# Other orders in the merge, the norms and the end of a decoder layer, and high-part products first in its second feed-forward

## Chip, cores and metric

The kernel runs on the eight cores of one Trainium2 chip, each with its own copy of the same program and its own slice of the tokens. The cores exchange nothing. The time of a run is the device time of the slowest core, in microseconds (us), and a kernel's time is the median of its runs.

## What is computed

One inference step of a decoder layer, for a prompt of 512 tokens and 8 sample tokens, model width 1024, in float32:

```python
def _half_ffn(h, g_pre, g_post, w_gate, w_up, w_down):
    u = _rms(h, g_pre)
    f = (jax.nn.silu(u @ w_gate) * (u @ w_up)) @ w_down
    return h + 0.5 * _rms(f, g_post)

def _merge(h, oa, ob, ga, gb, p_a, p_b, w_o, g_post):
    ya, yb = oa @ p_a, ob @ p_b
    m = jax.nn.sigmoid(ga) * ya + jax.nn.sigmoid(gb) * yb
    return h + _rms(m @ w_o, g_post)

hp = _half_ffn(hp, *ffn1)                       # hidden width 2816
qa, ka, va, qb, kb, vb, ga, gb = split(_rms(hp, g_mix_pre) @ w_in)
oa, ob = mixer(...)                             # windowed attention, stick-breaking attention
hp = _merge(hp, oa, ob, ga, gb, *out_w)
hp = _half_ffn(hp, *ffn2)
```

## The kernel before

**Tiling.** Each core owns 66 rows (64 prompt tokens and 2 sample tokens). FFN1 and the keys and values are computed for all 512 tokens on every core, features on the partitions; queries, gates, merge and FFN2 only for the 66 rows, rows on the output partitions and 512 columns per product.

**Two parts.** To keep float32 precision every operand is split into a high part (rounded) and a low part (the rest), and a product is three matmuls into one PSUM bank: high by high, high by low, low by high (`product`, L1456 to L1458). ScalarE makes the high parts of the weights (`hi` L628 whole, `tops` L638 in two halves), and the low parts are made by GpSimd in FFN1 (`lo`, L571) and by VectorE from there on (`low`, L983, two halves of 128x1024). A product may start when its weights' low parts are done (`wait_split`), since all three matmuls stand together.

**The weight stream.** The weights come as 1 MB chunks in a fixed order (`STREAM`): u and d for FFN1, then keys, values, queries, g0 to g7 (gates), pa, pb0, pb1, wo0 to wo3 (merge), and for FFN2 G (gate), V (up) and D (down) chunks, at its end G10, V10, D8, D9, D10. SyncE issues one DMA for each, into one of ten raw buffers, as soon as the low part of the chunk that lay there is made. The split parts have three slots (`HL = 3`): `tops` of a chunk waits until the chunk three places ahead is used up (`wait_through`), and for its own DMA (`wait_raw`).

**Order.** Each engine runs its own program in the order in which it is written out; semaphores tie them: `full` and `read` of each PSUM bank, `hi_made` and `low_made` for weights, `mt_top` for the high part of the turned m, `u2_top` and `u2_split` for the high and low part of FFN2's input, `out_sq`, `out_sum` and `root2_made` for the norms. `RESULT` fixes the bank of each result.

**FFN1.** For each block b of two hidden tiles TensorE does gate and up of tiles 2b+2 and 2b+3, then the eight down tiles `d{b}_0` to `d{b}_7` in banks 4 to 7, 4 to 7. VectorE does `gate_up` for a hidden tile (x_up, hid_hi L1048, hid_lo L1050) and adds the down tiles to f with `add_down` (L1063); tile 4 needs the bank of tile 0.

**Merge.** pa and pb give the two terms, VectorE combines them (`add_b`), TensorE turns m by halves (`turn_m`), ScalarE and VectorE split it (`top_of_m`, `low_m`), and TensorE multiplies it with wo0 to wo3 into wo_0 and wo_1. The norm takes the squares on ScalarE, their sum on VectorE, the root on ScalarE, the reciprocal on VectorE. h is turned, split, and FFN2 begins with Ug0. Between merge and turn `keep_clock` fills with 9 products of ones.

**End.** hidden tile 5 is turned between the two halves of D8 and needed by D10. D9 and D10 go by halves of the output columns, so that D_0 ends ahead of D_1.

Of the kernel before, what the change touches and what calls it, by code (L numbers as in the profile page):

```python
# [77 lines left out]
START_FILL, MERGE_FILL = 24, 9  # L78
# [131 lines left out]
def step_program(nc, w_stream, x_t, gains_in, b_bias, b_bias_s, ident_in, mask_in, bias_in, s_bias_in, ka_cache,  # L210
# [139 lines left out]
    with ctx:  # L350
# [87 lines left out]

        def piece_of(t, n):

            _, k0, k1 = PIECES[n]
            return t.rearrange("p (e k) -> p e k", e=2)[:, :, k0 * P:k1 * P]
# [179 lines left out]
        def _(act):  # L622
# [7 lines left out]
            def tops(c):  # L630
# [5 lines left out]
                for part in range(2):  # L636
# [269 lines left out]
            tops("wo2")  # L906
            top_of_m(1)
            tops("wo3")
# [17 lines left out]
            root_of_sum(1)  # L926
# [42 lines left out]
            root_of_sum(2)  # L969

        @block.vector
        def _(dve):
# [3 lines left out]
            def low(c):  # L976

                i = AT[c]
                for part in range(2):
# [56 lines left out]
            def up_part(j, g=None):  # L1036
# [11 lines left out]
                dve.tensor_copy(hid_hi[where], x)  # L1048
                drain()
                dve.tensor_tensor(hid_lo[where], x, hid_hi[where].bitcast(F32), ALU.subtract).then_inc(hid_made, 1)  # L1050

            def gate_up(j, g=None):
                gate_part(j, g)
                up_part(j, g)
# [283 lines left out]

            add_b(0)
            low("wo0")  # L1340
# [49 lines left out]
            for r in range(2):  # L1390
                low_u2(r)
            low("G1")
# [21 lines left out]
            for i in range(AT["V1"], len(STREAM)):  # L1414
# [4 lines left out]
                if ends_block(done, "G") and b:  # L1419
                    low_hidden(b - 1)  # L1420
# [731 lines left out]
```

## Time and profile before

| | us |
|---|---|
| median of 3 runs | 652.76 |
| lowest, highest | 650.18, 653.13 |
| the profiled execution | 652.81 |
| its span, slowest core (core 3) | 651.0 |
| spans of the eight cores | 645.6 to 651.0 |
| busy on core 3: TensorE, VectorE, ScalarE, GpSimd | 634.2, 402.6, 284.0, 177.9 |
| HBM read | 107.32 MB |

The span is the time from the first to the last instruction of the core. Idle time of an engine is put down to the instruction that released it. Stages on core 3: FFN1 to about 345, keys, values and attention to 524, with the gates from 482, merge to 545, norm and turn to 549, FFN2 from there, its last products until 645.

### The profile page before, as it was taken

What the parts mean: (1) busy time and instruction counts of PE and PEld (TensorE: products, weight loads), DVE (VectorE), ACT (ScalarE), POOL (GpSimd) and SP (SyncE); (2) the same over time, 40 slices, a digit from 0 to 9 for tenths busy, and PEclk for the clock granted to TensorE, in tenths of its full rate; (3) what the DMA queues carried; (4) which work ended last, traced back from release to release, by engine and by line L of the source; (5) the groups of instructions that cost most, each with busy time, mean ns of one, the idle gap of its engine ahead of it and who ended that gap; (6) DMA issues with size and microseconds to landing.
All of it is one profiled execution on the core that took longest, in us unless ns stands there. A gap on an engine that the chain in (4) does not pass through costs nothing.

```text
span 651.0 us, 8696 instructions; the slowest of 8 cores (645.6 to 651.0 us)
## 1 busy us (share of the span) xinstructions
PE 634.2 (97%) x3566; PEld 510.6 (78%) x3566; DVE 402.6 (62%) x533; ACT 284.0 (44%) x344; POOL 177.9 (27%) x88
## 2 busy tenths in 40 slices
PE   8989999999999999999999999999999998999995
PEld 7778888887878788787889999999996654656573
DVE  5684242426262636353554499866769788899885
ACT  5732121131221212121211663584486667877783
POOL 0172535256353544444452410010410000000000
PEclk9989999999999999999999999999999999999999
DMA  7723232494413132222321132362499999999970
GB/s 200 209 73 122 73 121 71 144 317 180 130 65 129 66 113 82 100 94 86 109 72 62 68 124 95 113 212 73 147 310 268 325 342 333 344 346 343 331 277 17
DMA packets 20803, 108.83 MB, mean 167 GB/s; under 512 B 3584, under 2 KB 6658, under 8 KB 8666
## 3 DMA queue, kind: packets, MB, share of 16 engines
q1 hardware_dynamic: 19836, 105.50, 48.7%
q0 software_dynamic: 640, 2.10, 1.2%
q10 hardware_dynamic: 288, 0.68, 0.4%
q8 instruction: 28, 0.46, 0.3%
q14 instruction: 11, 0.09, 0.0%
HBM read 107.32 MB, written 0.95 MB: 166 GB/s over the span
## 4 chain that ended last, share of the span: by engine, by line
PE 84%; DVE 9%; DMA 3%; SPq 1%; ACT 1%; issue 1%; DVEq 1%
PE bank L1456 27%; PE bank L1458 26%; PE bank L1457 26%; DVE hid_lo L1050 3%; DMA raw<-w_stream 3%; DVE w_lo L983 2%; SPq L501 1%; DVE x_up L1045 1%; DVE x_up L1040 1%; PE bank L1697 1%; PE bank L1582 1%; DVE f L1063 1%; DVE rinv L1026 1%; SPq L504 0%; DVEq L974 0%
## 5 line engine op out<-in xcount | busy, mean ns | idle before, releaser
L571 POOL TENSOR_TENSOR w_lo<-raw,w_hi 128x1024 fp32r<-128x1024 f32 x64 | 158.8, 2504 | 202.1 <-ACT w_hi L628 202.1
L1456 PE MATMUL bank<-u_hi,w_hi 128*128 128x512 f32 (+2 forms) x464 | 167.9, 362 | 3.0 <-DVE sg L1033 2.4
L1457 PE MATMUL bank<-u_lo,w_hi 128*128 128x512 f32 (+2 forms) x464 | 166.7, 359 | 0.0
L1458 PE MATMUL bank<-u_hi,w_lo 128*128 128x512 f32 (+2 forms) x464 | 166.6, 359 | 0.0
L628 ACT ACTIVATE w_hi<-raw 128x2048 fp32r<-128x2048 f32 x34 | 65.3, 1921 | 191.9 <-PE bank L1458 121.1
L983 DVE TENSOR_TENSOR w_lo<-raw,w_hi 128x1024 fp32r<-128x1024 f32 x88 | 103.3, 1218 | 16.0 <-ACT w_hi L638 15.8
L638 ACT ACTIVATE w_hi<-raw 128x1024 fp32r<-128x1024 f32 x88 | 88.2, 1055 | 35.3 <-PE bank L1458 35.1
L1456 PEld LDWEIGHTS bank<-u_hi,w_hi 128*128 128x128 f32 x464 | 87.9, 189 | 17.1 <-issue 3.4
L1457 PEld LDWEIGHTS bank<-u_lo,w_hi 128*128 128x128 f32 x464 | 88.1, 190 | 12.8
L1458 PEld LDWEIGHTS bank<-u_hi,w_lo 128*128 128x128 f32 x464 | 88.0, 190 | 12.7
L1456 PE MATMUL bank<-hid_hi,w_hi 128*128 128x512 f32 (+1 forms) x192 | 72.1, 376 | 1.4 <-DVE f L1063 1.4
L1040 DVE TENSOR_TENSOR x_up<-bank,rinv 128x512 f32<-128x512 f32 (+1 forms) x24 | 15.5, 646 | 90.3 <-PE bank L1458 90.3
L1458 PE MATMUL bank<-hid_hi,w_lo 128*128 128x512 f32 (+1 forms) x192 | 71.3, 372 | 0.0
L1457 PE MATMUL bank<-hid_lo,w_hi 128*128 128x512 f32 (+1 forms) x192 | 71.3, 372 | 0.0
L1456 PE MATMUL bank<-w_hi,u_hi 128*128 128x256 f32 (+2 forms) x200 | 66.6, 333 | 0.9 <-DVE u_lo L1380 0.9
L1458 PE MATMUL bank<-w_hi,u_lo 128*128 128x256 f32 (+2 forms) x200 | 66.1, 330 | 0.0
L1457 PE MATMUL bank<-w_lo,u_hi 128*128 128x256 f32 (+2 forms) x200 | 65.9, 330 | 0.0
L1063 DVE TENSOR_TENSOR f<-f,bank 128x512 f32<-128x512 f32 (+1 forms) x80 | 50.3, 657 | 24.6 <-PE bank L1458 24.3
L1033 DVE TENSOR_TENSOR sg<-bank,rinv 128x512 f32<-128x512 f32 (+1 forms) x24 | 15.5, 646 | 57.6 <-PE bank L1458 57.5
L1050 DVE TENSOR_TENSOR hid_lo<-x_up,hid_hi 128x512 fp32r<-128x512 f32 (+1 forms) x24 | 44.3, 1845 | 1.8
L685 ACT ACTIVATE sg<-sg 128x512 f32<-128x512 f32 (+1 forms) x24 | 14.2, 592 | 68.3 <-DVE sg L1033 68.3
L1456 PEld LDWEIGHTS bank<-hid_hi,w_hi 128*128 128x128 f32 x192 | 36.2, 188 | 10.0 <-DVE f L1063 3.9
(255 smaller groups left out, 829.8 us busy)
## 6 DMA issues: line engine op xcount, KB each, us to landing
raw<-w_stream SPq DMA_DIRECT2D x78, 1024.0 KB, 10.5
raw_lane<-w_stream SPq DMA_DIRECT2D x5, 1024.0 KB, 17.9
raw_value<-w_stream SPq DMA_DIRECT2D x4, 1024.0 KB, 20.7
raw_late<-w_stream SPq DMA_DIRECT2D x3, 1024.0 KB, 19.4
raw_last<-w_stream SPq DMA_DIRECT2D x3, 1024.0 KB, 21.3
h<-x_t SPq DMA_DIRECT2D x3, 512.0 KB, 9.4
raw<-w_stream SPq DMA_DIRECT2D x6, 256.0 KB, 10.7
raw_once<-w_stream SPq DMA_DIRECT2D x1, 1024.0 KB, 10.4
```

What stands on the lines that cost most here:

```text
L571: done = pool.tensor_tensor(w_lo[:, i % HL, cols], w_raw(STREAM[i])[:, cols], w_hi[:, i % HL, cols].bitcast(F32), ALU.subtract)
L628: act.activation(w_hi[:, i % HL, :], w_raw(STREAM[i]), ACT.Copy).then_inc(hi_made, 1)
L638: act.activation(w_hi[:, i % HL, cols], w_raw(c)[:, cols], ACT.Copy).then_inc(hi_made, 1)
L685: act.activation(x, x, ACT.Silu).then_inc(sg_made, 1)
L983: dve.tensor_tensor(w_lo[:, i % HL, cols], w_raw(c)[:, cols], w_hi[:, i % HL, cols].bitcast(F32), ALU.subtract).then_inc(low_made, 1)
L1033: dve.tensor_tensor(x, bank_of(result)[:, 0:x.shape[1]], rinv[:, columns(g)], ALU.mult).then_inc(read_of(result), 1)
L1040: dve.tensor_tensor(x, bank_of(result)[:, 0:x.shape[1]], rinv[:, columns(g)], ALU.mult).then_inc(read_of(result), 1)
L1050: dve.tensor_tensor(hid_lo[where], x, hid_hi[where].bitcast(F32), ALU.subtract).then_inc(hid_made, 1)
L1063: dve.tensor_tensor(f[:, t, at], f[:, t, at], src, ALU.add).then_inc(read_of(result), 1)
L1456: pe.matmul(out, a_hi, x_hi, start=first, stop=False)
L1457: pe.matmul(out, a_hi, x_lo, start=False, stop=False)
L1458: return pe.matmul(out, a_lo, x_hi, start=False, stop=last)
```

## The change

It moves instructions on four engines and changes two small computations.

- FFN1, VectorE: `gate_up` of tile 2b+3 takes a `meanwhile`, which does `add_down` of `d{b}_0` between hid_hi and hid_lo.
- Gates, TensorE: `scores_a` goes to the middle of the second half of gate 0.
- Merge, TensorE: `turn_m(0)` comes three products later. The wo products go by chunk and column half in `merge_part`, which uses the new `tops_first`: the high by high products of the part, then (for wo0) the high by low ones of the weights, then the low part of m, each group with its own wait. Merge, ScalarE and VectorE: `tops` and `low` of pb1, wo0, wo2, wo3 and G0 by halves around `o_b`, `add_b`, `top_of_m` and `low_m`.
- Norms: the first half's sum of squares becomes the bias of the root (`SITE`), which takes the second half's sum as its input. The factor 0.5 of the last norm goes into the root (4.0), and the doubling pass over `gain_rows` falls away.
- Turn: one and four `keep_clock` products behind the two transposes of h.
- FFN2, TensorE: gate and up chunks of 512 columns go by `first_up_part`, high by high first, then the low part of the input, then the low part of the weights.
- End: ScalarE makes the top of D10 ahead of `turned_hidden(5)`; VectorE makes the low parts of D9 and D10 by halves around `hidden(5)` and `low_hidden(5)`.

```diff
-START_FILL, MERGE_FILL = 24, 9
+START_FILL, MERGE_FILL, TURN_FILLS = 24, 9, (1, 4)
+SITE = (1.0, 4.0)
...
-            tops("pb1")
+            tops("pb1", (0,))
             wait_read(act, "so_b")
             act.activation(o_b_hi[:], o_b[:], ACT.Copy).then_inc(o_top, 1)
+            tops("pb1", (1,))
...
             tops("wo2")
+            tops("wo3", (0,))
             top_of_m(1)
-            tops("wo3")
+            tops("wo3", (1,))
...
-            def root_of_sum(count):
-                act.wait_ge(out_sum, count)
-                act.activation(stat[0:M, 25:26], stat[0:M, 24:25], ACT.Sqrt, bias=eps[0:M, 0:1],
-                               scale=1.0 / D).then_inc(root2_made, 1)
+            def root_of_sum(site):
+                act.wait_ge(out_sum, site + 1)
+                act.wait_ge(out_sq, 3 * site + 2)
+                act.activation(stat[0:M, 25:26], stat[0:M, 23:24], ACT.Sqrt, bias=stat[0:M, 24:25],
+                               scale=SITE[site] / D).then_inc(root2_made, 1)
...
+                if b != UPS - 1:
+                    tops(STREAM[i])
                 if STREAM[i] == f"D{BLK - 1}":
                     turned_hidden(UPS - 1)
-                if b != UPS - 1:
-                    tops(STREAM[i])
...
-                gate_up(2 * b + 3)
-                for t in range(KD):
+                gate_up(2 * b + 3, meanwhile=lambda: add_down(f"d{b}_0", 0, slice(None), first=b == 0))
+                for t in range(1, KD):
                     add_down(f"d{b}_{t}", t, slice(None), first=b == 0)
...
+            low("wo0", (0,))
             add_b(0)
-            low("wo0")
+            low("wo0", (1,))
             low_m(0)
             low("wo1")
             add_b(1)
-            low("wo2")
+            low("wo2", (0,))
             low_m(1)
+            low("wo2", (1,))
+            low("wo3")
+            low("G0", (0,))
             dve.wait_ge(gain_rows_ready, 16)
-            dve.tensor_scalar(gain_rows[:, 1, :], gain_rows[:, 1, :], 0.5, None, ALU.mult)
-            for c in ("wo3", "G0"):
-                low(c)
...
-                dve.wait_ge(out_sq, 3 * site + 2)
-                dve.tensor_tensor(stat[0:M, 24:25], stat[0:M, 22:23], stat[0:M, 23:24], ALU.add).then_inc(out_sum, 1)
+                dve.wait_ge(out_sq, 3 * site + 1)
+                dve.tensor_scalar(stat[0:M, 24:25], stat[0:M, 22:23], SITE[site] / D, SITE[site] * EPS, ALU.mult,
+                                  ALU.add).then_inc(out_sum, 1)
...
+                if b == UPS - 1:
+                    low(STREAM[i], (0,))
                 if b == UPS - 1 and ends_block(done, "G"):
                     hidden(b)
                 if b == UPS - 1 and ends_block(done, "V"):
                     low_hidden(b)
...
                 if b == UPS - 1:
-                    low(STREAM[i])
+                    low(STREAM[i], (1,))
...
+            def tops_first(result, chunk, kw, cols, x_hi, x_lo, k0, first, last, wait_x, low_early=False):
+                top, low = parts(chunk, kw)
+                out = begin(result) if first else bank_of(result)
+                out = out[0:M, 0:cols.stop - cols.start]
+                wait_top(pe, chunk)
+                for k in range(kw):
+                    pe.matmul(out, x_hi[:, k0 + k, :], top[:, k, cols], start=first and k == 0, stop=False)
...
+                if low_early:
+                    with_low(False)
+                wait_x()
+                for k in range(kw):
+                    mm = pe.matmul(out, x_lo[:, k0 + k, :], top[:, k, cols], start=False,
+                                   stop=last and low_early and k == kw - 1)
+                if not low_early:
+                    mm = with_low(last)
...
-            scores_a(0)
-            scores_a(1)
-            gate_part(0, 1)
+            gate_part(0, 1, between=all_scores_a)
...
+            merge_part(0, 0)
+            merge_part(0, 1)
+            merge_part(1, 0)
             turn_m(1)
+            merge_part(1, 1)
+            for c in (2, 3):
+                merge_part(c, 0)
+                merge_part(c, 1)
...
                 turn_rows(f"ot_{r}", h_o[:, r * N:(r + 1) * N], 4)
+                keep_clock(bank_of("mt_0"), TURN_FILLS[r])
...
+            def first_up_part(chunk, result, e):
+                if result == "Ug0":
+                    pe.wait_ge(u2_top, e + 1)
+                mm = tops_first(result, chunk, 4, slice(0, N), u2_hi, u2_lo, 4 * e, e == 0, e == 1,
+                                lambda: pe.wait_ge(u2_split, e + 1))
```

VectorE at the end of `gate_up(2b+3)` in FFN1, before (f is the sum of the down tiles, hid_hi and hid_lo the parts of the hidden tile):

```order
L1045 TENSOR_TENSOR x_up<-x_up,sg 128x512 [waits sg_made]
L1048 CAST hid_hi<-x_up 128x512
L1050 TENSOR_TENSOR hid_lo<-x_up,hid_hi 128x512
L1063 TENSOR_TENSOR f<-f,bank 128x512 [waits full4]
L1063 TENSOR_TENSOR f<-f,bank 128x512 [waits full5]
```

The same place now:

```order
L1056 TENSOR_TENSOR x_up<-x_up,sg 128x512 [waits sg_made]
L1059 CAST hid_hi<-x_up 128x512
L1076 TENSOR_TENSOR f<-f,bank 128x512 [waits full4]
L1063 TENSOR_TENSOR hid_lo<-x_up,hid_hi 128x512
L1076 TENSOR_TENSOR f<-f,bank 128x512 [waits full5]
```

The add of bank 4 (down tile 0) has moved ahead of hid_lo.

TensorE at the first wo products of the merge, before (mt_hi and mt_lo are the parts of the turned m):

```order
L1458 MATMUL bank<-w_hi,o_b_lo 66x512
L1456 MATMUL bank<-w_hi,mt_hi 66x512 [waits read0,low_made,read6]
L1457 MATMUL bank<-w_lo,mt_hi 66x512
L1458 MATMUL bank<-w_hi,mt_lo 66x512
L1456 MATMUL bank<-w_hi,mt_hi 66x512
```

The same place now:

```order
L1477 MATMUL bank<-w_hi,o_b_lo 66x512
L1851 MATMUL bank<-w_hi,mt_hi 66x512 [waits hi_made,read0,mt_top]
L1851 MATMUL bank<-w_hi,mt_hi 66x512
L1856 MATMUL bank<-w_lo,mt_hi 66x512 [waits low_made]
L1856 MATMUL bank<-w_lo,mt_hi 66x512
L1864 MATMUL bank<-w_hi,mt_lo 66x512 [waits read6]
```

One wait ahead of everything has become three, each ahead of the products that need it.

ScalarE at the end of FFN2, before (raw_value is the buffer of D10, hid_hi of 128x132 the last hidden tile):

```order
L638 ACTIVATE w_hi<-raw 128x1024 [waits raw_in1,full6]
L638 ACTIVATE w_hi<-raw 128x1024
L951 ACTIVATE hid_hi_127<-bank 128x132 [waits full1]
L638 ACTIVATE w_hi<-raw_value 128x1024 [waits raw_in8,full7]
L638 ACTIVATE w_hi<-raw_value 128x1024
```

The same place now:

```order
L645 ACTIVATE w_hi<-raw 128x1024 [waits raw_in1,full6]
L645 ACTIVATE w_hi<-raw 128x1024
L645 ACTIVATE w_hi<-raw_value 128x1024 [waits raw_in8,full7]
L645 ACTIVATE w_hi<-raw_value 128x1024
L962 ACTIVATE hid_hi_127<-bank 128x132 [waits full1]
```

The top of D10 now stands ahead of the last hid_hi.

## Rows read from the trace of the kernel before

**Rows 1.** Cores: span and mean granted clock of TensorE.

```profile
core 3: 651.0 us, clock 0.994
core 4: 645.6 us, clock 0.998
core 5: 650.6 us, clock 0.995
```

**Rows 2.** Waits of TensorE, core 3: us in total, times, longest.

```profile
PE bank L1456 <- DVE sg L1033: 2.4, 1, 2.4
PE bank L1456 <- DVE f L1063: 1.4, 6, 0.4
PE bank L1456 <- DVE mt_lo L1336: 1.0, 2, 0.8
```

**Rows 3.** Stages: us, busy of five engines, TensorE clock, DMA share, GB/s.

```profile
480.00:524.00 44.00, 43.46 (x431) 30.64 (x429) 35.49 (x66) 32.08 (x46) 0.67 (x2) 1.00 1.01 305
524.00:545.00 21.00, 18.52 (x85) 10.30 (x83) 18.82 (x22) 12.64 (x16) 0.00 (x0) 1.00 0.99 338
...
550.00:554.00 4.00, 4.00 (x12) 2.19 (x11) 4.00 (x4) 2.73 (x5) 0.00 (x0) 0.57 1.01 342
554.00:628.00 74.00, 74.00 (x334) 44.20 (x333) 65.91 (x63) 58.68 (x64) 0.00 (x0) 1.00 0.99 341
```

**Rows 4.** Timeline of FFN1: start, duration, engine, instruction, [idle before <-releaser].

```profile
92.71 0.69 DVE L1050 TENSOR_TENSOR hid_lo<-x_up,hid_hi 128x512 fp32r<-128x512 f32 x1
...
98.81 0.69 DVE L1063 TENSOR_TENSOR f<-f,bank 128x512 f32<-128x512 f32 x1 [0.67 <-PE bank L1458]
...
131.45 0.69 DVE L1063 TENSOR_TENSOR f<-f,bank 128x512 f32<-128x512 f32 x1 [0.68 <-PE bank L1458]
...
157.93 2.40 POOL L571 TENSOR_TENSOR w_lo<-raw,w_hi 128x1024 fp32r<-128x1024 f32 x1 [5.66 <-ACT w_hi L628]
...
157.98 2.90 DVE L1050 TENSOR_TENSOR hid_lo<-x_up,hid_hi 128x512 fp32r<-128x512 f32 x1
...
160.81 3.11 DVE L1063 TENSOR_TENSOR f<-f,bank 128x512 f32<-128x512 f32 x5
...
161.54 0.50 PE L1456 MATMUL bank<-hid_hi,w_hi 128*128 128x512 f32 x1 [0.20 <-DVE f L1063]
...
330.51 0.69 DVE L1063 TENSOR_TENSOR f<-f,bank 128x512 f32<-128x512 f32 x1 [0.67 <-PE bank L1458]
```

**Rows 5.** Timeline of TensorE in gate 0: the first product of `scores_a`.

```profile
489.98 0.86 PE L1761 MATMUL bank<-k_a,q_a 64*64 64x384 f32 x4 [0.54 <-DVE q_a L1176]
```

**Rows 6.** Timeline of TensorE in the merge, with the fills behind it.

```profile
531.48 0.45 PE L1456 MATMUL bank<-w_hi,mt_hi 128*66 128x512 f32 x1 [0.77 <-DVE mt_lo L1336]
...
540.61 0.45 PE L1456 MATMUL bank<-w_hi,mt_hi 128*66 128x512 f32 x1 [1.28 <-DVE w_lo L983]
...
544.81 2.17 PE L1502 MATMUL bank<-ones 128*128 128x128 f32 x18
```

**Rows 7.** Timeline of TensorE: the first product of FFN2.

```profile
549.44 0.45 PE L1456 MATMUL bank<-w_hi,u_hi 128*66 128x512 f32 x1 [0.87 <-DVE u_lo L1380]
```

**Rows 8.** Timeline of the end, three engines: the work on D10.

```profile
637.01 0.28 ACT L951 ACTIVATE hid_hi<-bank 128x132 fp32r<-128x132 f32 x1 [1.92 <-PE bank L1648]
637.18 2.00 ACT L638 ACTIVATE w_hi<-raw_value 128x1024 fp32r<-128x1024 f32 x2
...
638.19 0.28 DVE L1411 TENSOR_TENSOR hid_lo<-bank,hid_hi 128x132 fp32r<-128x132 f32 x1
638.39 2.35 DVE L983 TENSOR_TENSOR w_lo<-raw_value,w_hi 128x1024 fp32r<-128x1024 f32 x2
...
640.89 0.41 PE L1456 MATMUL bank<-w_hi,hid_hi 128*66 128x512 f32 x1 [0.96 <-DVE w_lo L983]
```

**Rows 9.** D10's DMA: its issue, and the us from issue to landing.

```profile
610.74 0.33 SPq L493 DMA_DIRECT2D raw_value<-w_stream  x1
...
raw_value<-w_stream SPq DMA_DIRECT2D x1, 1024.0 KB, 23.1
```

More of the change, by code:

```diff
@@ L437, in wait_low, with wait_top @@
                 eng.wait_ge(low_made, 2 * (i - TAIL0) + 2)
+        def wait_top(eng, chunk):
+            eng.wait_ge(hi_made, TAIL0 - PIECED + 2 * (AT[chunk] - TAIL0) + 2)
         def piece_of(t, n):
@@ L628, in hi, with tops @@
                 act.activation(w_hi[:, i % HL, :], w_raw(STREAM[i]), ACT.Copy).then_inc(hi_made, 1)
-            def tops(c):
+            def tops(c, halves=range(2)):
                 i = AT[c]
@@ L635, in tops @@
                 wait_raw(act, c)
-                for part in range(2):
+                for part in halves:
                     cols = slice(part * CH // 2, (part + 1) * CH // 2)
@@ L968, in _ @@
             squares(("D_0", "D_1"))
-            root_of_sum(2)
+            root_of_sum(1)
         @block.vector
@@ L974, in drain, with low @@
                 dve.drain()
-            def low(c):
+            def low(c, halves=range(2)):
                 i = AT[c]
-                for part in range(2):
+                for part in halves:
                     cols = slice(part * CH // 2, (part + 1) * CH // 2)
@@ L1391, in _ @@
                 low_u2(r)
+            low("G0", (1,))
             low("G1")
@@ L1818, in last_pair, with with_low @@
                     for e, chunk in enumerate(pair):
-                        if between and r == 1 and e == 1:
-                            between()
                         if awaited and r == 0 and e == 1:
                             wait_read(pe, awaited)
-                        rows_part(results, chunk, 2, x_hi, x_lo, k0 + 2 * e, first and e == 0, e == 1, only=r)
+                        rows_part(results, chunk, 2, x_hi, x_lo, k0 + 2 * e, first and e == 0, e == 1, only=r,
+                                  between=between if (r, e) == (1, 1) else None)
+            def tops_first(result, chunk, kw, cols, x_hi, x_lo, k0, first, last, wait_x, low_early=False):
[5 more added lines that the diff above has]
+                    pe.matmul(out, x_hi[:, k0 + k, :], top[:, k, cols], start=first and k == 0, stop=False)
+                def with_low(end_here):
+                    wait_split(chunk)
+                    for k in range(kw):
+                        mm = pe.matmul(out, x_hi[:, k0 + k, :], low[:, k, cols], start=False,
+                                       stop=end_here and k == kw - 1)
+                    return mm
+                if low_early:
+                    with_low(False)
+                wait_x()
+                for k in range(kw):
+                    mm = pe.matmul(out, x_lo[:, k0 + k, :], top[:, k, cols], start=False,
+                                   stop=last and low_early and k == kw - 1)
+                if not low_early:
+                    mm = with_low(last)
+                if last:
+                    end(mm, result)
+                return mm
             def gate_part(c, e, between=None):
@@ L1933, in _, with merge_part @@
             last_pair(("pb_0", "pb_1"), ("pb0", "pb1"), o_b_hi, o_b_lo, 0, first=True, between=lambda: turn_m(0))
-            wait_read(pe, "mt_0")
-            rows_part(("wo_0", "wo_1"), "wo0", 2, mt_hi, mt_lo, 0, True, False)
-            rows_part(("wo_0", "wo_1"), "wo1", 2, mt_hi, mt_lo, 2, False, False, only=0)
+            def merge_part(c, r):
+                if r == 0 and c % 2 == 0:
+                    pe.wait_ge(mt_top, c // 2 + 1)
+                mm = tops_first(f"wo_{r}", f"wo{c}", 2, slice(r * N, (r + 1) * N), mt_hi, mt_lo, 2 * c, c == 0, c == 3,
+                                lambda: wait_read(pe, f"mt_{c // 2}"), low_early=c == 0)
+                if r and c < 3:
+                    mm.then_inc(part_used, 1)
+            merge_part(0, 0)
+            merge_part(0, 1)
+            merge_part(1, 0)
             turn_m(1)
-            rows_part(("wo_0", "wo_1"), "wo1", 2, mt_hi, mt_lo, 2, False, False, only=1)
-            wait_read(pe, "mt_1")
-            last_pair(("wo_0", "wo_1"), ("wo2", "wo3"), mt_hi, mt_lo, 4)
+            merge_part(1, 1)
+            for c in (2, 3):
+                merge_part(c, 0)
+                merge_part(c, 1)
             keep_clock(bank_of("mt_0"), MERGE_FILL)
```

20 lines of the change are left out of this document (15 added, 5 removed).

## Prediction

> **What bounds the kernel now.** I read the cores first. The profiled execution took 652.81 us, with a span of 651.0 on core 3 and 1.8 around it; the shown median is 652.76, so the sum is made against 652.8. Core 4 does the same work in 645.6 [rows 1]. What core 3 has besides is a wait of 2.4 us for the first gate tile (the weights of the start landed late) [rows 2], a stretch at the start of FFN1 with a lower clock, and another at 550. Then the waits of TensorE: it is busy 97% of the span, and what it waits for is VectorE, in three places, the down products of FFN1, the merge [rows 2], and the last weight chunk [rows 8]. The stage table adds the two facts that decide this case. From 550 to 554 the granted clock is 0.57, so TensorE ran mostly at 1.2 GHz instead of 2.4. And in every stage shown, 480 to 628, the DMA engines are busy 99 to 101% of the time, at about 340 GB/s from 524 on, while nobody waits for DMA [rows 3]. So the end of the kernel has two limits close to each other: TensorE, which needs a chunk of 1.05 MB every 12 instructions of 0.23 us (2.8 us), and the stream, which brings one every 3.1 us (1.05 MB at 341 GB/s). The stream lives on a lead that it built up earlier. How much is left of that lead caps what this change can give.
>
> **FFN1: the moved accumulation.** In the loop over down blocks the DVE add of tile 0 (`add_down`, L1063) now stands ahead of `hid_lo` (L1050). At 157.98 `hid_lo` starts 0.05 us after GpSimd's w_lo product and takes 2.90 us; at 92.71, with GpSimd idle, the same instruction took 0.69 [rows 4]. The first of the five adds then starts at 160.81, and TensorE, which needs that bank for tile 4, starts only at 161.54 with "DVE f" named. Undisturbed, a block takes 131.45 - 98.81 = 32.64 us; the six after that take 330.51 - 131.45 = 199.06, which is 3.22 more than 6 x 32.64 [rows 4]. In the new order the add (one operand in PSUM) runs at 158.0 to 158.6, tile 0 being complete by then: its six instructions of 0.23 began 24 of them ahead of 161.2, at 155.7. `hid_lo` then asks at 158.6, still within GpSimd's first half (157.93 + 2.40 = 160.33), and ends as before at about 160.9. The next add ends at 161.5; its bank is wanted at 162.5 (tile 4 was due at 161.2, tile 5 comes six instructions later). All nine loops get the new order, six of them stall today: gain 3.2, at worst 0.
> Here a rule of the Trainium skill bears on the case (SBUF — State Buffer, "SBUF: two separate sides"): VectorE and GpSimd share one port pair as an exclusive lock, taken for a whole instruction, also by a VectorE operation with two SBUF inputs, while one that reads PSUM does not need it. By that rule the moved add is free. The trace agrees: the five adds beside GpSimd's second half took 3.11 us, 0.62 each.
>
> **Gate 0 and the scores.** `scores_a` moves into the second half of gate 0, behind its first six products. They cover the wait of 0.54 us for q_a [rows 5] and then some restart time: gain 0.6. The score chain starts 0.5 later on VectorE; its next consumer on TensorE comes after gate 1, so this is hidden, though g3's low part then has only about 0.3 to spare.
>
> **Merge.** Its stalls today are 1.0 for mt_lo in two waits [rows 2], of which 0.77 at the first wo product, and 1.28 for the low part of wo3 [rows 6]; 2.3 in all, and some 0.05 for each restart. New: turn_m(0) comes three products later (m_made is there), the first products need only the top of m and the weights' tops. VectorE loses the 0.6 us doubling of gain_rows and does half of wo0 before the adds. Working it through with the same durations, TensorE enters the wo products at 530.2 instead of 531.48, waits about 0.25 for m_made(2), finds each low part about ready, and finishes near 542.0 instead of 544.81: gain 2.3 to 2.8, I take 2.5. If wo2 and wo3 still come late, 1.3.
>
> **Norms.** The sum of the two halves' squares becomes a bias made early. VectorE's path there was one small add, then `fo`, then the reciprocal; `fo` remains, so each site gives only 0.1, not the root's 0.3.
>
> **Turn to FFN2.** The wait for u_lo was 0.87 [rows 7]. Four fills now stand behind the second transpose; 18 such instructions (9 fills) took 2.17 [rows 6], so four take 0.96, as long as the wait: no gain, no loss. One fill between the transposes fits in the wait for h_o. The clock: 4 us at 0.57 cost 4.00 x 0.43 = 1.7 us [rows 3]. With fills in place of idling I expect that gone; if not, 0. Core 4 has a mean clock of 0.998 today against core 3's 0.994 [rows 1], so there is little there to win.
>
> **High parts first in gate and up.** Same number of matmuls, same operands, only low parts wanted 1.8 us (8 x 0.23) later. Nothing waits there today, so by itself 0; it makes late chunks cheaper.
>
> **The end.** TensorE waits 0.96 for D10's low part [rows 8]. Making D10's top ahead of hid_hi, and D9's low part in halves around `hidden(5)`, gives 1.1 if D10 has landed.
>
> **The cap.** In front of the end the gains after 480 would be 0.6 + 2.5 + 0.1 + 1.7 + 1.1 = 6.0 on core 3. But D10's DMA was issued at 610.74 and landed 23.1 later, at 633.8, and ScalarE took it up at 637.18 [rows 8, 9]: a lead of 3.3 us. With the DMA engines full, landing does not move when TensorE gets faster; only what happens before the stream is saturated (before 480 [rows 3]) moves it, which is the 3.2 of FFN1. From landing, in the new order on ScalarE and VectorE: two halves of top 2.00, hid_hi 0.28, its low part 0.28, the second half of w_lo 1.18, and some 0.2 of hand-offs = 3.95. Note that hid_hi now stands behind a chunk that may not be there; this costs 0.6 just when D10 is late. So D10 can start at 633.8 + 3.95 = 637.8 instead of 640.89 [rows 8]: of the 6.0, 3.1 count, and 2.9 become waits for DMA. Sum: 3.2 + 3.1 + 0.1 (last norm) = 6.4; 652.8 - 6.4 = **646.4 us**. The slowest core should again be one with a late start; another core, ahead by 4 or 5 us, does not set the time.
> The skill's same page, in its table of paths ("A bandwidth-pool intuition that's wrong"), gives about 358 GB/s between HBM and one core. At that rate the last 25 chunks would land 25 x (3.08 - 2.93) = 3.7 us earlier, an estimate from that page, and the cap would vanish. The trace shows 341 with the engines 99% busy, so I stay with the cap; the rule is what rival A would need.
>
> **Rivals.**
> A, no cap: the stream speeds up or its lead is larger than the landing row says. Then 3.2 + 6.0 + 0.1 = 9.3: 643.5. For it: no DMA wait appears today. Against: 341 GB/s at 99% [rows 3] and a lead of only 3.3 [rows 8, 9]. Chance 0.10.
> B, the change does not do what it says in FFN1: hid_lo and the adds still make the bank late, because GpSimd's phase moves along. Then 3.1 + 0.1: 649.6, on the edge of no difference. Against: the add only needs a bank that is full at 157.3 (155.7 + 1.4 and its tail). Chance 0.12.
> C, slower: `hid_lo`, asking at 158.6 and not next to GpSimd's start, is passed over and gets through only after the second half (160.33 + 2.40 = 162.7). It ends at 163.3, the next add at 163.9, TensorE starts tile 5 at 164.0 instead of 162.5. Six blocks x 1.45 = 8.7 of new stall against the 3.2 of old; with the 3.2 behind, 652.8 + 8.7 - 3.2 - 3.2 = 655.1. It decides once hid_lo ends later than 161.9. For it: 2.90 us shows that it can be held for a whole instruction. Against: today GpSimd's halves give way between them. Chance 0.03.
> By the skill's rule the one who holds the lock keeps it for one instruction, which speaks against C.
> D, the start: cores differ by up to 5 us through late first weights; a milder draw gives 644, a worse one 648, with the same mechanism. This widens the forecast, whose chance is 0.75.
>
> **How the numbers follow.** Forecast 0.75 at 646.4, with its own range 644 to 648.5. The range for 8 in 10 takes in D and B and leaves out A's lower half and C: 643.8 to 649.6. Measurements of this kernel can tell about 0.5% (3.3 us) from no change. Faster by more: all of the forecast, A and a part of B, 0.86. Within: most of B and a poor draw, 0.11. Slower: C, 0.03.
>
> **What would show each step.** FFN1: blocks 32.64 us apart throughout, no wait of TensorE for f, hid_lo still near 2.3. Merge: wo products end 2.5 us earlier against the gates. Clock 1.00 on core 3 in the first 5 us of FFN2. The cap: ScalarE's tops of the last chunks wait for "DMA raw", TensorE has short waits in the last five chunks and one near 1 us before D10, while its landing has moved by 3.2 only. If D10 is taken up long after landing, the cap is wrong; if the blocks of FFN1 stay at 33.15, the first term is.

## The result, and the profile after

| | before | after |
|---|---|---|
| median, us | 652.8 (650.18 to 653.13) | 645.62 (644.91 to 645.99) |
| ratio, 95% interval | | 0.9894 (0.987 to 0.9919) |
| span of the slowest core | 651.0 (core 3) | 643.8 (core 0) |
| spans of the eight cores | 645.6 to 651.0 | 638.5 to 643.8 |

The changed kernel is 7.2 us faster, 0.8 more than forecast. Runs in which one die worked at a lower clock are left out, here and below. The slowest core is another one than before, so I first looked at what each has at its start.

The waits of TensorE on core 0 after the change (us in total, times, longest); they answer to [rows 2]:

```profile
PE bank L1475 <- DVE sg L1044: 1.8, 1, 1.8
PE bank L1475 <- DVE w_lo L994: 1.6, 3, 0.6
PE bank L1475 <- DVE hid_lo L1428: 1.3, 2, 0.8
...
PE bank L1667 <- DVE h_o L1384: 0.4, 1, 0.4
PE bank L1667 <- DVE m_tok L1344: 0.4, 1, 0.4
```

The waits for `f` and `mt_lo` are gone. New are waits for `w_lo` and `hid_lo`, and the timeline of TensorE says where they stand, all in the last 30 us:

```profile
614.50 0.45 PE L1475 MATMUL bank<-w_hi,hid_hi 128*66 128x512 f32 x1 [0.46 <-DVE hid_lo L1428]
...
617.92 0.42 PE L1475 MATMUL bank<-w_hi,hid_hi 128*66 128x512 f32 x1 [0.41 <-DVE w_lo L994]
...
621.53 0.33 PE L1475 MATMUL bank<-w_hi,u_hi 128*66 128x256 f32 x1 [0.62 <-DVE w_lo L994]
...
628.49 0.44 PE L1475 MATMUL bank<-w_hi,hid_hi 128*66 128x512 f32 x1 [0.81 <-DVE hid_lo L1428]
...
633.71 0.41 PE L1475 MATMUL bank<-w_hi,hid_hi 128*66 128x512 f32 x1 [0.57 <-DVE w_lo L994]
```

That is 2.87 us (the prediction expected 2.9 of waits for DMA). The releaser named is VectorE, but it is not the cause: VectorE had been held up by a chunk whose high part ScalarE could only make when its transfer had landed. For the last three waits ScalarE's timeline shows it. The chunk behind 621.53 is the one taken up at 618.01, that behind 628.49 the one at 624.64, that behind 633.71 the one at 629.57. The first two waits go back in the same way to the chunks that ScalarE took up at 610.64 and 614.32, after 1.18 and 0.82 us of waiting for DMA.

```profile
618.01 2.01 ACT L645 ACTIVATE w_hi<-raw 128x1024 fp32r<-128x1024 f32 x2 [1.68 <-DMA raw<-w_stream]
620.51 2.01 ACT L645 ACTIVATE w_hi<-raw_late 128x1024 fp32r<-128x1024 f32 x2 [0.48 <-DMA raw_late<-w_stream]
624.64 2.01 ACT L645 ACTIVATE w_hi<-raw_last 128x1024 fp32r<-128x1024 f32 x2 [2.12 <-DMA raw_last<-w_stream]
...
629.57 2.01 ACT L645 ACTIVATE w_hi<-raw_value 128x1024 fp32r<-128x1024 f32 x2 [0.39 <-DMA raw_value<-w_stream]
631.48 0.26 ACT L962 ACTIVATE hid_hi<-bank 128x132 fp32r<-128x132 f32 x1
```

Before, ScalarE took D10 up 3.3 us after it had landed [rows 8, 9]. Now it waits 0.39 and starts 0.1 after the landing. D10's issue and its time to landing (629.5), as in [rows 9]:

```profile
601.27 0.33 SPq L500 DMA_DIRECT2D raw_value<-w_stream  x1
...
raw_value<-w_stream SPq DMA_DIRECT2D x1, 1024.0 KB, 28.2
```

The stages of core 0 (us, busy of the five engines, TensorE's clock, DMA share, GB/s), which answer to [rows 3]:

```profile
480.00:524.00 44.00, 44.00 (x414) 28.76 (x413) 37.71 (x70) 29.44 (x43) 0.67 (x2) 1.00 1.01 310
524.00:545.00 21.00, 20.25 (x110) 12.98 (x109) 18.27 (x26) 18.15 (x27) 0.00 (x0) 1.00 0.99 334
545.00:550.00 5.00, 5.00 (x23) 2.99 (x22) 4.91 (x6) 4.55 (x6) 0.00 (x0) 1.00 1.00 336
550.00:554.00 4.00, 4.00 (x19) 2.32 (x17) 4.00 (x4) 4.00 (x5) 0.00 (x0) 1.00 0.99 344
554.00:620.00 66.00, 65.13 (x293) 38.48 (x292) 56.46 (x54) 48.06 (x53) 0.00 (x0) 1.00 1.00 338
```

The merge stage is busy 20.25 of 21 us instead of 18.52, the clock stays at 2.4 GHz (1.00), and the stream is as full and as fast as before. The timeline of VectorE in FFN1 (the last two rows of the first block, then the second block's start):

```profile
98.29 0.69 DVE L1076 TENSOR_TENSOR f<-f,bank 128x512 f32<-128x512 f32 x1 [0.67 <-PE bank L1477]
99.65 0.69 DVE L1076 TENSOR_TENSOR f<-f,bank 128x512 f32<-128x512 f32 x1 [0.67 <-PE bank L1477]
...
155.94 0.68 DVE L1076 TENSOR_TENSOR f<-f,bank 128x512 f32<-128x512 f32 x1
156.71 2.28 DVE L1063 TENSOR_TENSOR hid_lo<-x_up,hid_hi 128x512 fp32r<-128x512 f32 x1
158.92 2.62 DVE L1076 TENSOR_TENSOR f<-f,bank 128x512 f32<-128x512 f32 x4
```

`hid_lo` is still held up beside GpSimd (2.28 instead of 0.69), but one add stands ahead of it and nobody waits.

**One measure for all cores.** The last add of FFN1's first block is in every kernel here; call its start A (99.65 in the rows above; 101.53 on core 3 before, the row below, from VectorE's timeline). What lies ahead of A is the draw of the start.

```profile
101.53 0.69 DVE L1063 TENSOR_TENSOR f<-f,bank 128x512 f32<-128x512 f32 x1 [0.67 <-PE bank L1458]
```

I read A, the first transpose of `h_o` (H), D10's landing (L: issue plus time to landing) and the end of the span (E) on each core of each profile. The medians of eight cores, with the lowest and highest of the last column:

| kernel | A to H | A to L | L to E | A to E |
|---|---|---|---|---|
| before | 446.4 | 532.8 | 16.6 | 549.4 (548.1 to 550.3) |
| after | 439.4 | 529.5 | 14.3 | 543.7 (541.0 to 544.5) |

Before, L to E ran from 15.4 to 18.3, as chance had it: the landing did not set the end. After, it is 14.2 to 14.5 on all eight cores: each core ends a fixed time after its last weights have landed. From A on the change brings 5.7 us in the median; the other 1.5 of the 7.2 is the draw of the start between the two slowest cores (A at 101.53 and 99.65, 1.9 us) less the scatter of the landings.

### The profile page after: what moved, and what is told of

It reads as the page before. It is cut to its first block, busy times and chain, and to the rows that moved or that the text cites. A ratio compares the mean times of both kernels' runs of the same rounds, so it can differ in the third digit from the quotient of the medians.

```text
span 643.8 us, 8712 instructions; the slowest of 8 cores (638.5 to 643.8 us)
## 1 busy us (share of the span) xinstructions
PE 631.5 (98%) x3576; PEld 510.6 (79%) x3576; DVE 397.6 (62%) x532; ACT 283.6 (44%) x344; POOL 178.0 (28%) x88
## 4 chain that ended last, share of the span: by engine, by line
PE 78%; DMA 11%; DVE 7%; SPq 2%; ACT 1%; DVEq 1%; issue 0%; ACTq 0%
PE bank L1475 24%; PE bank L1477 24%; PE bank L1476 24%; DVE w_lo L994 5%; DMA raw_last<-w_stream 5%; DMA raw_late<-w_stream 4%; DMA raw<-w_stream 2%; SPq L508 1%; SPq L511 1%; PE bank L1716 1%; PE bank L1601 1%; DVE rinv L1037 1%; ACT w_hi L645 0%; PE bank L1667 0%; DVEq L985 0%
## 5 line engine op out<-in xcount | busy, mean ns | idle before, releaser
L692 ACT ACTIVATE sg<-sg 128x512 f32<-128x512 f32 (+1 forms) x24 | 14.2, 593 | 68.2 <-DVE sg L1044 68.2
L1063 DVE TENSOR_TENSOR hid_lo<-x_up,hid_hi 128x512 fp32r<-128x512 f32 (+1 forms) x24 | 40.6, 1692 | 1.9
L1477 PEld LDWEIGHTS bank<-hid_hi,w_lo 128*128 128x128 f32 x192 | 36.2, 188 | 6.3
L1476 PEld LDWEIGHTS bank<-hid_lo,w_hi 128*128 128x128 f32 x192 | 36.2, 188 | 6.2
L1475 PE MATMUL bank<-w_hi,u_hi 128*128 128x256 f32 (+1 forms) x120 | 34.6, 288 | 0.6 <-DVE w_lo L994 0.6
```

What stands on the lines that cost most here:

```text
L692: act.activation(x, x, ACT.Silu).then_inc(sg_made, 1)
L1475: pe.matmul(out, a_hi, x_hi, start=first, stop=False)
L1476: pe.matmul(out, a_hi, x_lo, start=False, stop=False)
L1477: return pe.matmul(out, a_lo, x_hi, start=False, stop=last)
```

## The experiments

The runs came in three groups of four, each group on one chip beside the kernel before. The time of a run hangs on the worst start of eight cores, and chips differ (the kernel before: 652.2, 653.1 and 655.4), so the ratio is given, and the distances from A decide where tenths matter. The times in the expectations are counted from the 645.6 of the result; on another chip the ratio is the thing to compare. Each run has one profile, and the median over its cores moves too: the changed kernel itself has an A to E of 543.7 in the table above and 545.6 in e9, where four cores lost 2 to 4 us ahead of H.

| run | median, us | ratio to before | A to H | A to L | L to E | A to E |
|---|---|---|---|---|---|---|
| e1 | 649.4 | 0.9963 (0.9941 to 0.9985) | 442.8 | 529.1 | 16.3 | 545.3 (544.8 to 549.7) |
| e2 | 649.3 | 0.9955 (0.9935 to 0.9975) | 442.5 | 533.2 | 14.1 | 547.4 (543.8 to 549.6) |
| e3 | 643.7 | 0.9866 (0.9832 to 0.99) | 439.4 | 505.9 | 34.5 | 540.3 (540.2 to 542.5) |
| e4 | 652.1 | 0.9994 (0.9974 to 1.0014) | 445.9 | 513.4 | 35.2 | 548.1 (547.9 to 550.3) |
| e5 | 648.4 | 0.9929 (0.9906 to 0.9952) | 441.8 | 529.7 | 14.4 | 544.1 (542.3 to 546.5) |
| e6 | 647.2 | 0.9912 (0.9892 to 0.9932) | 439.8 | 531.2 | 14.3 | 545.8 (542.7 to 546.4) |
| e7 | 648.4 | 0.9925 (0.9905 to 0.9945) | 439.8 | 530.3 | 14.6 | 544.9 (542.4 to 547.3) |
| e8 | 646.4 | 0.991 (0.9888 to 0.9932) | 439.4 | 530.3 | 14.1 | 544.4 (541.8 to 545.5) |
| e9 | 649.7 | 0.9905 (0.9883 to 0.9927) | 440.8 | 531.3 | 14.3 | 545.6 (541.8 to 548.1) |
| e10 | 648.4 | 0.9892 (0.9868 to 0.9917) | 439.4 | 531.6 | 12.9 | 544.7 (541.9 to 546.3) |
| e11 | 647.5 | 0.9882 (0.9847 to 0.9917) | 442.1 | 508.9 | 34.2 | 543.0 (542.3 to 545.8) |
| e12 | 649.3 | 0.9899 (0.988 to 0.9919) | 439.6 | 530.0 | 14.0 | 544.6 (543.0 to 550.4) |

**e1, the FFN1 move alone.** The kernel before, with

```diff
-                gate_up(2 * b + 3)
-                for t in range(KD):
+                gate_up(2 * b + 3, meanwhile=lambda: add_down(f"d{b}_0", 0, slice(None), first=b == 0))
+                for t in range(1, KD):
```

> The kernel before with the FFN1 move alone (the add of tile 0 ahead of hid_lo); everything behind is the old order. Theory: six blocks of FFN1 each lose 0.54 us of stall on VectorE and GpSimd's shared port, 3.2 in all, and since this lies ahead of the stretch in which the DMA engines are full, TensorE and the stream both move forward: 652.8 - 3.2 = 649.6 us, with the blocks 32.64 apart throughout and no wait of TensorE for f. Rival: the blocks are really faster for another reason (a milder start draw), then 652.8 and blocks of 33.15 from the second on. Rival: the stream does not move with FFN1, then D10's landing stays at about 633.8 and DMA waits of ScalarE appear near the end although TensorE's old order gives nothing there.

652.2 became 649.4; "no wait for f" holds. A to H fell by 3.6 and A to L by 3.7 in the median. To the turn of m, which both have in the same place, undisturbed cores took 427.3 before and 424.1 now: 3.2. So the term is right, and the landing moves with it: what is won ahead of the full stream moves the stream.

**e2, the changed kernel without it.**

> The changed kernel with FFN1 as it was before. Theory of the cap (the end is set by the landing of D10's weights plus 4.2 us): FFN1's 3.2 moves both the arithmetic and the stream, so all of it is lost: 645.6 + 3.2 = 648.8 us, and the waits of ScalarE for raw chunks stay as they are (some 2 to 4 us of DMA waits shown for TensorE's chain). Rival, no cap: also 648.8, but with DMA waits gone. Rival, the gain of FFN1 is partly absorbed behind because the stream is saturated before FFN1's gain reaches it: 645.6 to 647.

649.3. The waits for `f` are back as in [rows 2], here in the list of waits of its core 0:

```profile
PE bank L1475 <- DVE f L1076: 1.4, 6, 0.4
```

Against the changed kernel, A to H rises by 3.1, A to L by 3.7 and A to E by 3.7, and L to E stays (14.1 and 14.3): the end follows the landing, and the landing follows FFN1. The 3.1 is the size to trust; the 3.7 have the scatter of the landings in them. The rival that said the gain would be absorbed falls.

**e3 and e4, half the bytes.** In the changed kernel and in the kernel before:

```diff
-                sp.dma_start(w_raw(STREAM[n]), w_stream[n]).then_inc(raw_in[RAW_AT[n]], 16)
+                part = slice(0, CH // 2 if n >= AT["G0"] and RAW_AT[:n].count(RAW_AT[n]) > (RAW_AT[n] == 6) else CH)
+                sp.dma_start(w_raw(STREAM[n])[:, part], w_stream[n][:, part]).then_inc(raw_in[RAW_AT[n]], 16)
```

> The changed kernel, but 30 of the last 33 weight chunks (G0 on) load only their first half of 0.52 MB; the other half keeps what was in the buffer, so the products of the second feed-forward use partly old weights. All instructions of TensorE, ScalarE and VectorE stay. Theory of the cap: the chunks land long before they are wanted, D10 starts at what TensorE and VectorE allow: 540.8 (first product) + 91.45 (what the kernel before took from there to D10) - 1.7 (clock) - 1.0 (end) = 629.5 instead of 633.7, so 645.6 - 4.2 = 641.4 us, and no engine waits for DMA. Rival, no cap (the short waits of the last five chunks come from VectorE and ScalarE's own order): 645.6 us, TensorE's waits for w_lo and hid_lo unchanged.

> The kernel before with the same 30 chunks loaded by half, so again the second feed-forward uses partly old weights. Theory: in the kernel before the stream had a lead of 3.3 us at D10 and nobody waited for it, so 652.8 us (within 0.3), with the fall of the clock at 550 to 554 still there. Rival: full DMA engines slow the other engines by themselves (their accesses to SBUF), then halving the traffic gives time here too, 650 or less, and part of what the thinned changed kernel gains is that and not the cap.

The kernel before does not care: 652.1 against 652.2, and A to E covers the same 548 to 550. Its median is 1.3 lower (548.1 against 549.4), mostly because the clock fell on two cores instead of four: on the cores where it did not fall, H to E is 102.0 to 102.2 in both. The changed kernel does care: A to E falls from 543.7 to 540.3, and seven of the eight cores lie between 540.2 and 540.5 (the eighth lost 2.3 ahead of H, where the loads are still full). In the profile of the result the lowest is 541.0. These are all waits of TensorE on core 0 of e3:

```profile
PE bank L1476 <- DVE sg L1045: 2.2, 1, 2.2
PE bank L1476 <- DVE w_lo L1014: 1.3, 1, 1.3
PE bank L1522 <- DVE ones L1006: 1.1, 1, 1.1
PE bank L1668 <- DVE h_o L1385: 0.4, 1, 0.4
PE bank L1668 <- DVE m_tok L1345: 0.3, 1, 0.3
```

The first three belong to the start. None is left behind the turn of `h_o`, and in its stages the DMA engines are no longer full:

```profile
554.00:620.00 66.00, 66.00 (x299) 39.33 (x297) 60.29 (x57) 51.18 (x57) 0.00 (x0) 1.00 0.58 190
620.00:640.00 20.00, 16.80 (x100) 11.96 (x98) 14.14 (x19) 11.53 (x18) 0.00 (x0) 0.98 0.00 1
```

So the cap is shown: 3.4 us in the median core. Without it the change would bring 549.4 - 540.3 = 9.1 in the median and not 5.7; counted from e4, with fewer falls of the clock, it is 548.1 - 540.3 = 7.8. The time, 643.7, missed my 641.4, because the slowest core had a late start (A at 101.97 on core 0), which I had not allowed for.

**e5 and e11, the old merge.** The changed kernel with the merge's old order on the three engines, shown for TensorE (e11: with the thinned loads of e3 as well):

```diff
-            merge_part(0, 0)
-            merge_part(0, 1)
-            merge_part(1, 0)
+            wait_read(pe, "mt_0")
+            rows_part(("wo_0", "wo_1"), "wo0", 2, mt_hi, mt_lo, 0, True, False)
+            rows_part(("wo_0", "wo_1"), "wo1", 2, mt_hi, mt_lo, 2, False, False, only=0)
             turn_m(1)
-            merge_part(1, 1)
...
+            rows_part(("wo_0", "wo_1"), "wo1", 2, mt_hi, mt_lo, 2, False, False, only=1)
+            wait_read(pe, "mt_1")
+            last_pair(("wo_0", "wo_1"), ("wo2", "wo3"), mt_hi, mt_lo, 4)
```

> The changed kernel with the merge in its old order (products of wo0 to wo3, their tops and low parts as before), all else changed. The new merge brought 2.7 us ahead of the second feed-forward. Theory of the cap: without the stream the changed kernel takes 643.7 (the thinned one); 2.7 more on TensorE gives 646.4, which is above the 645.6 that the stream allows, so 646.4 us, that is 0.8 of the 2.7 shows and 1.9 is absorbed; the DMA waits of ScalarE at the end shrink by as much. Rival, every stall counts where it stands: 645.6 + 2.7 = 648.3 us.

> The changed kernel with the merge in its old order and 30 of the last 33 weight chunks loaded only by half (the second feed-forward uses partly old weights). It stands to the thinned changed kernel as the run with the old merge stands to the changed kernel. Theory of the cap: without the stream's limit the merge shows in full: from FFN1's first block to the end 540.25 + 2.7 = 542.9 us on an undisturbed core, while with full loads it made only 0.75 on the mean of the cores; time 643.7 + 2.7 = 646.4. Rival, the merge is worth little in itself: 541.0 and 644.5.

At H the old merge costs 2.4 (e5) and 2.7 (e11) in the median, 2.1 between the undisturbed cores of the two thinned kernels (441.4 and 439.35). At the end it costs 543.0 - 540.3 = 2.7 with thin loads (2.1 between the fastest cores) and 544.1 - 543.7 = 0.4 with full ones. The merge's gain is real, and the stream swallows most of it. The 0.4 is smaller than the scatter between two profiles of one kernel (543.7 and 545.6), so it says that little is left, not how much; e6, e7 and e8, with the new merge on the same chip as e5, end no earlier after A (545.8, 544.9, 544.4) than e5 (544.1). Three cores of e5 (0, 3 and 5) end 100.9 us after H, as the cores of the thinned kernels do, so there TensorE's own work is the limit as well, which is what the theory said of this kernel. The timed result alone could not say so: 0.9929 against 0.9894 of the changed kernel looks like 2.3 us, nearer to the rival. But the profiled run's slowest core had A at 102.8, the intervals overlap, and the eight cores again end 14.4 after their landing (one 16.3). I take the cores' distances for the verdict, and would not stake it on the clock time.

**e6, no fills at the turn.**

```diff
-START_FILL, MERGE_FILL, TURN_FILLS = 24, 9, (1, 4)
+START_FILL, MERGE_FILL, TURN_FILLS = 24, 9, (0, 0)
```

> The changed kernel without the fills of the turn to FFN2 (none behind the first transpose, none behind the second). If the fills keep the clock, the granted clock in the first 5 us of FFN2 is again near 0.6 on cores where it is 1.00 now, 1.7 us of time lost there; theory of the cap: this is absorbed by the waits for DMA (1.9 us of slack), so 645.6 us, within 0.4. Rival: clock falls and the loss shows in full, 647.3. Rival: the clock stays at 1.00 (then the new order of the merge, not the fills, kept it), 645.6 with unchanged DMA waits.

The clock stays at 1.00 on all eight cores. First a core of the kernel before, then a core of e6, both in 545 to 550:

```profile
545.00:550.00 5.00, 4.13 (x14) 2.39 (x15) 4.63 (x7) 4.08 (x7) 0.00 (x0) 0.66 1.03 341
```

```profile
545.00:550.00 5.00, 5.00 (x24) 2.92 (x23) 4.91 (x7) 4.56 (x5) 0.00 (x0) 1.00 1.03 321
```

In the kernel before, four of eight cores fall to the lower clock between 545 and 555, in e1 and e4 (old merge, no fills) two of eight each, at about the same place; in e5 and e11 (old merge, fills) none of sixteen, in e6 (new merge, no fills) none of eight. So each part alone seems to keep it. For the new merge alone that rests on the eight cores of one profile: with 8 falls in 24 cores, eight without a fall would come by luck once in 25 times. Ahead of the fall TensorE was busy 18.5 of the 21 us from 524 to 545 on core 3 [rows 3]; core 4 was busy 17.5 and kept its clock, so the busy time alone does not tell which core falls. The fills cost a little: without them the first product came 1.46 us after H on core 1 (539.29 to 540.75), with them 1.82 on core 0 (538.94 to 540.76). Under the cap neither counts.

**e7, hid_hi ahead of D10's top (shown for ScalarE, VectorE likewise); e8, with a late gain row.**

```diff
-                if b != UPS - 1:
-                    tops(STREAM[i])
                 if STREAM[i] == f"D{BLK - 1}":
                     turned_hidden(UPS - 1)
+                if b != UPS - 1:
+                    tops(STREAM[i])
```

> The changed kernel, but hid_hi and its low part stand ahead of D10's top and low part again on ScalarE and VectorE. Theory of the cap: on the path from D10's landing to its first product stand now two tops of 1.0, hid_hi 0.28, its low part 0.28, the second low half 1.2 and hand-offs, 4.2 in all; hid_hi and its low part can run while the chunk is under way, so the path becomes about 3.6 and the time 645.6 - 0.6 = 645.0 us; TensorE's wait for hid_lo (0.8 before D9's second half) goes too. Rival, TensorE is the bound at the end: the old place of hid_hi is worth nothing or costs the 0.5 to 1.0 us that the order of before paid at D10, 645.6 to 646.6.

> The run before (hid_hi first), and in addition the second half of gain_rows (264 KB, which only the final norm needs) is loaded behind the last weight chunk and not ahead of pb1. Theory of the cap: 264 KB fewer ahead of the last weights at 340 GB/s are 0.78 us of earlier landing, so 645.0 - 0.8 = 644.2 us, close to the 643.7 of the kernel with thinned loads. Rival, landing is not set by the full stream: 645.0, unchanged against the run before.

The expectation for e7 was wrong. L to E did not shrink by 0.6; it is 14.6 instead of 14.3. ScalarE's timeline on core 3, where D10 had landed at 632.0, shows why:

```profile
632.74 0.28 ACT L962 ACTIVATE hid_hi<-bank 128x132 fp32r<-128x132 f32 x1 [1.13 <-PE bank L1667]
632.92 2.00 ACT L645 ACTIVATE w_hi<-raw_value 128x1024 fp32r<-128x1024 f32 x2
```

ScalarE stood before the transpose of the hidden block with a chunk ready behind it. I had counted 0.6 for two instructions and left out the wait of the first. The note in the prediction (0.6 lost when D10 is late) has the same gap. The old place pays only when D10 lands after hid_hi is made: on cores 1 and 5 of e8 ScalarE still waited for D10 behind hid_hi, and L to E is 13.7 and 13.8, against 13.9 to 14.0 on seven cores of e12, which has the new order and the same late gain row. On the other cores it runs up to 14.6. So the runs show no net gain of either order. e8, with the second gain row loaded last, came to 646.4, but its landing did not come earlier (A to L 530.3, as in e7); this is no evidence for the gain row.

**e9, the changed kernel again; e12, the late gain row alone; e10, with D9's products first.**

```diff
-            last_pair(("D_0", "D_1"), (f"D{BLK - 2}", f"D{BLK - 1}"), hid_hi2, hid_lo2, 2 * (BLK - 2),
-                      awaited=f"hh{UPS - 1}")
+            rows_part(("D_0", "D_1"), f"D{BLK - 2}", 2, hid_hi2, hid_lo2, 2 * (BLK - 2), False, False)
+            wait_read(pe, f"hh{UPS - 1}")
+            rows_part(("D_0", "D_1"), f"D{BLK - 1}", 2, hid_hi2, hid_lo2, 2 * (BLK - 1), False, True)
```

> The changed kernel itself again, as the base for the three others on the same chip. Theory of the cap: on every core the end comes 14.2 to 14.5 us behind the landing of D10's weights, and the distance from the last add of FFN1's first block to the end is 541 to 546 us, not the 540.2 to 540.5 that seven of the eight cores of the thinned kernel have. 645.6 us, or up to 1 more if this chip starts later. Rival, TensorE bounds some cores: these show 540.3 and a landing more than 15 us ahead of the end.

> The changed kernel with the late second gain row alone. 270 KB at 341 GB/s are 0.79 us: theory of the cap, D10 lands 0.8 earlier against FFN1's first block (529.0 becomes 528.2) and the time falls by 0.8, 644.8 us if the changed kernel gives 645.6 here. Rival, the loads of the last stretch are paced by the buffers that come free and not by bytes: landing and time unchanged.

> The changed kernel with two edits against the cap: the second gain row (264 KB, needed by the last norm alone) is loaded behind the last weight chunk, and the last pair runs D9's twelve products first and D10's twelve behind (before: six of D9, six of D10, six of D9, six of D10). From D10's landing the path is then 4.2 + 12 products of 0.23 + the tail, 1.4 us less than 14.3, so about 12.9; TensorE's waits ahead of D10 stay. With the landing 0.8 earlier: up to 0.6 + 0.8 = 1.4 us faster than the changed kernel, about 644.2 us. Rival, the tail needs the first half's sum early (its squares and its product under the gain now have only six products to run beside): the second edit gives nothing or loses up to 0.5; then 644.8 to 645.6.

e9 repeats the ratio of the result (0.9905) on a chip where the kernel before is 2.6 us slower than on the first, and all eight cores end 14.0 to 14.4 after the landing. Its time, 649.7, and its longest A to E, 548.1, lie above what was expected: four of the cores were 2 to 4 us late at H. The list of ScalarE's waits in 500 to 525 on the worst, core 2, says why:

```profile
ACT w_hi L645 <- DMA raw<-w_stream: 8.6, 3, 3.6
```

A second stretch, the attention's last products, is thus on some cores also at the stream's limit. It is no effect of the change: in the kernel before, ScalarE waited 2.1 to 3.0 us for a chunk near 518 on five of the eight cores (0, 1, 5, 6 and 7).

e12: A to L is 530.0 against 531.3, but on cores not late at H it is 529.8 against 529.1, so whether 270 KB fewer move the landing stays open; the scatter between cores (527.7 to 536.5) is larger than 0.8. e8 and e10, with the same late row, did not land earlier either. e10: L to E fell by 1.4, as expected, with no loss in the tail; but e12, with the late row alone, already has 0.3 of it (14.0), so 1.1 belongs to the order of the products, and why the late row gives 0.3 there is open. The time, 648.4 against 649.7, points the same way, but the intervals overlap and A to E gained only 0.9. It may be the best of these kernels; it is not shown to beat the changed one.

## Why the prediction was right, and where not

The forecast was made on core 3: A 101.53, landing 532.31 - 3.2 later, 3.95 to D10's first product, 10.11 to the end (651.0 - 640.89), 0.1 off for the last norm, 1.8 around. What core 0 had: A 99.65, landing 529.82 later, 4.24, 10.09. The sum was 0.8 too high, and four differences make it up: -1.9 from the start, +0.7 from the landing, +0.3 from the path behind it, and +0.1 because the last norm's gain does not show there. So the closeness is in part luck: with core 3's start and all else as measured, the time would have been 645.6 + 1.9 = 647.5, 1.1 above the forecast and still inside its range.

- **FFN1, 3.2:** right, in both directions (3.2 in e1, 3.1 in e2). The reason holds too: [rows 4] showed adds at 0.62 beside GpSimd, and the four adds after `hid_lo` now take 2.62, 0.66 each, while `hid_lo` took 2.28. Rival C, that `hid_lo` would be passed over until the second half ends, did not come. That a VectorE operation with one input in PSUM stays clear of the port that VectorE shares with GpSimd is what the Trainium skill says (SBUF — State Buffer, "SBUF: two separate sides"); the 0.66 agrees.
- **Gate 0, 0.6:** the wait of [rows 5] is gone. TensorE's first product on `o_b_hi` moved by 5.72 (524.33 to 518.61), of which 5.10 came from FFN1 and the start: 0.62.
- **Merge, 2.5:** 2.7 between the two slowest cores, 2.1 on undisturbed cores of e3 and e11, 2.7 in their medians. Within the range given (2.3 to 2.8) or just below it.
- **Turn to FFN2, 0:** 0.2, with no wait left but `h_o` 0.39.
- **Clock, 1.7:** gone, but the reason given (the fills) is only one of two: the new merge alone seems to do it (e6). The size was a little high: in the kernel before, H to E is 103.5 to 103.6 on the four cores where the clock fell and 102.0 to 102.2 on the others, so 1.5. The prediction had counted this gain inside the cap, so the size did not matter.
- **The end, 1.1:** H to E without the cap is 102.1 to 102.2 in the old order (e4, cores without a fall of the clock) and 100.9 to 101.0 in the new (e3): 1.2. With the 0.2 of the turn taken off, 1.0 is left for the end and the last norm, against 1.1 + 0.1.
- **The cap.** This was the step that decided, and it is shown: L to E is 14.2 to 14.5 on eight cores of eight (predicted 3.95 + 10.11 = 14.1, less 0.1 for the last norm), and halving the bytes frees 3.4. What was off is the term of 3.95 from landing to product: 4.24 on core 0. I had let VectorE start on D10's low part as soon as its top was there. But VectorE was late itself: D8 had been taken up only at 624.64, after 2.12 us of waiting for DMA, the low parts of D8 and D9 and the work on the hidden tiles followed one another from there, and VectorE was done with D9 only at 631.0:

```profile
629.88 1.21 DVE L994 TENSOR_TENSOR w_lo<-raw,w_hi 128x1024 fp32r<-128x1024 f32 x1
631.01 1.22 DVE L994 TENSOR_TENSOR w_lo<-raw_value,w_hi 128x1024 fp32r<-128x1024 f32 x1
632.15 0.28 DVE L1428 TENSOR_TENSOR hid_lo<-bank,hid_hi 128x132 fp32r<-128x132 f32 x1
632.35 1.21 DVE L994 TENSOR_TENSOR w_lo<-raw_value,w_hi 128x1024 fp32r<-128x1024 f32 x1
```

That nobody waits for DMA in the kernel before holds for core 3, on which the forecast was made. On core 7 ScalarE waited for four of the last chunks, 0.47 to 1.27 us each, without TensorE being held at the end (L to E 15.4): the two limits were closer to each other there than the 3.3 us of core 3.

- **The start.** I took core 3's as given. It was a poor draw: in the changed kernel's profile the latest A is 99.65, but e3, e5 and e7 had one near 102 again. Rival D named this size; it is the largest of the four differences.
- **Rival A**, no cap, asked for a faster stream. The rows show 334 to 344 GB/s with the engines full, before and after, so the stream did not speed up. The figure that this rival needed, about 358 GB/s between HBM and one core in the Trainium skill (SBUF — State Buffer, "A bandwidth-pool intuition that's wrong"), was not reached in any of these rows. e3's A to E of 540.3 is where rival A would have ended (549.5 - 9.3 = 540.2).

## What to carry to other kernels

When an engine at 97% and a full DMA stream run side by side, compare the landing of the last transfer with the moment it is taken up: that lead (3.3 us here) bounds everything won after the stream has filled up, while a gain ahead of that point moves both and counts in full. To see what sets the end, take the distance from the last landing to the end on every core: if it is the same on all within a few tenths, as here, suspect the transfer, whatever engine the waits name, and load fewer bytes to see. And where a time hangs on the worst start of eight cores, measure from a fixed instruction behind the start. On the cores that nothing else disturbs this tells tenths (A to H is 439.3 to 439.4 on three or more cores of every kernel here with the new merge and the new FFN1); the median over the cores can still move by 2 us between two profiles of the same kernel.

## What was not expected of the hardware

- Halving the traffic of a full stream gave the kernel before nothing (652.1 and 652.2): DMA engines at 99% did not slow TensorE, ScalarE or VectorE by anything that shows (H to E 102.0 to 102.2 with full and with half loads, on cores without a fall of the clock).
- The landing of the same chunk, counted from A, differed between the cores of one run by 3.8 us (526.5 to 530.3 in the changed kernel's profile), with the same program and full queues; the reason is open.
- FFN1's waits for `f` add up to 1.4 us in the list [rows 2], but taking them away gave 3.2. The blocks, 33.15 against 32.64 apart, had told the true price; the list had not.
